# Norms of attention keys computed as 128x512 rows instead of small column tiles

### What is the reference?

```python
def rmsnorm(x, g):
    y = xf * lax.rsqrt(jnp.mean(xf * xf, axis=-1, keepdims=True) + EPS)
    return (y * g.astype(jnp.float32)).astype(x.dtype)
...
    k = jnp.concatenate([k_nope, k_r], axis=-1)
    return rmsnorm(k, k_norm), v
...
        s = jnp.einsum('bqhd,bkhd->bhqk', qi, k).astype(jnp.float32) * scale
        p = jax.nn.softmax(s, axis=-1)
        return jnp.einsum('bhqk,bkhv->bqhv', p.astype(v.dtype), v)
```

### What does the change do?

The key norms are now computed with the squares as the moving data. `pair_wide` (128 x 32: 16 columns for each head of a pair) is the stationary, and pair j writes its sums of squares into partitions 32j to 32j+31 of one 128x512 tile; one more product adds the squares of the rope part, which all heads share. ScalarE takes the root and VectorE the reciprocal of the 128x512 tile (`k_inv`, in space that was free). In `scores` one product of `first_wide` (32 partitions x 128) with the 32 partitions of the pair takes the place of eight products of 128 columns. The queries' rope squares go into free partitions of `q_two_sq`, so that each pair needs one product instead of two, and their sums get a root and a reciprocal of 128x4. In the order of TensorE the key norms go ahead of the rotation of the queries. GpSimd spreads the two constants at the start.

```diff
@@ gpsimd, at the start @@
+            e.wait_ge(S["pack_landed"], 16)
+            for wide_, name in ((pair_wide, "pair"), (first_wide, "first")):
+                n = wide_.shape[1] // 2
+                g.tensor_copy(wide_[:].rearrange("p (k n) -> p k n", k=2), const(name).unsqueeze(2).broadcast_to([P, 2, n]))                    .then_inc(S["wide"], 1)
@@ tensor @@
+            e.wait_ge(S["kr_roped"], 1)
+            e.wait_ge(S["wide"], 2)
+            for j in range(PAIRS):
+                mm(PS[j * STRIP:(j + 1) * STRIP, 0, :], pair_wide[:], ksq[:, j, :], start=True, stop=False, skip_group_check=True)
+            mm(PS[:, 0, :], ones[0:ROPE, 0:1].broadcast_to([ROPE, P]), kr_sq[0:ROPE, :], start=False, stop=True,
+               skip_group_check=True).then_inc(S["k_ss"], 1)
+
             e.wait_ge(S["q_copied"], 1)
             mm(PS[0:ROPE, 1, :], rconst("rot"), qr[0:ROPE, :, :], start=True, stop=True).then_inc(S["q_rot"], 1)
 
-            e.wait_ge(S["kr_roped"], 1)
-            pair = const("pair")
-            for kc in range(KB):
-                ks = slice(kc * P, (kc + 1) * P)
-                mm(PS[:, 0, kc * HEADS:(kc + 1) * HEADS], kr_sq[0:ROPE, ks], ones[0:ROPE, :], start=True, stop=False,
-                   skip_group_check=True)
-                for j in range(PAIRS):
-                    mm(PS[:, 0, kc * HEADS + 2 * j:kc * HEADS + 2 * j + 2], ksq[:, j, ks], pair, start=False, stop=j == PAIRS - 1,
-                       skip_group_check=True)
             for j in range(PAIRS):
-                o = PS[:, 0, KB * HEADS + j:KB * HEADS + j + 1]
-                mm(o, q_two_sq[:, j, :], ones[:, 0:1], start=True, stop=False)
-                ins = mm(o, qr_sq[0:ROPE, 2 * j * QS:2 * (j + 1) * QS], ones[0:ROPE, 0:1], start=False, stop=True)
-            ins.then_inc(S["heads_ss"], 1)
+                ins = mm(PS[:, 2, j:j + 1], q_two_sq[:, j, :], ones[:, 0:1], start=True, stop=True)
+            ins.then_inc(S["q_ss"], 1)
             mod_row(1, 6)
...
                 mm(PS[:, 4 + j % 2, :], qr[0:ROPE, 2 * j:2 * j + 2, :], kr[0:ROPE, :], start=False, stop=True)
-                for kc in range(KB):
-                    for k in range(2):
-                        a = kc * HEADS + 2 * j + k
-                        ins = mm(PS[k * QS:(k + 1) * QS, 6 + j % 2, kc * P:(kc + 1) * P],
-                                 r_heads[:, a:a + 1].broadcast_to([P, QS]), ident, start=True, stop=True)
-                ins.then_inc(S["scores_out"], 1)
+                strip = slice(j * STRIP, (j + 1) * STRIP)
+                mm(PS[:, 6 + j % 2, :], first_wide[strip, :], k_inv[strip, :],
+                   start=True, stop=True).then_inc(S["scores_out"], 1)
...
-            e.wait_ge(S["r_heads"], 1)
+            e.wait_ge(S["k_inv"], 1)
             scores(0)
@@ scalar @@
-            act(qr_sq[0:ROPE, :], PS[0:ROPE, 2, :], ACT.Square).then_inc(S["q_sq"], 1)
+            rope_heads = PS[0:ROPE, 2, :].rearrange("p (j k t) -> p j k t", j=PAIRS, k=2)
+
+            act(q_two_sq[64:64 + ROPE, :, 0:QS], rope_heads[:, :, 0, :], ACT.Square)
+            act(q_two_sq[0:ROPE, :, QS:2 * QS], rope_heads[:, :, 1, :], ACT.Square).then_inc(S["q_sq"], 1)
...
-            e.wait_ge(S["heads_ss"], 1)
-            act(r_heads[:], PS[:, 0, 0:KB * HEADS + PAIRS], ACT.Sqrt, bias=eps[:], scale=1.0 / QH).then_inc(S["heads_rt"], 1)
+            e.wait_ge(S["k_ss"], 1)
+            act(k_inv, PS[:, 0, :], ACT.Sqrt, bias=eps[:], scale=1.0 / QH).then_inc(S["k_rt"], 1)
+            e.wait_ge(S["q_ss"], 1)
+            act(r_heads[:], PS[:, 2, 0:PAIRS], ACT.Sqrt, bias=eps[:], scale=1.0 / QH).then_inc(S["heads_rt"], 1)
@@ vector, behind the rope of the queries @@
+            e.wait_ge(S["k_rt"], 1)
+            v_.reciprocal(k_inv, k_inv).then_inc(S["k_inv"], 1)
             e.wait_ge(S["heads_rt"], 1)
-            v_.reciprocal(r_heads[:], r_heads[:]).then_inc(S["r_heads"], 1)
-            e.wait_ge(S["r_heads"], 1)
-            ch(ts(q_scale[:], r_heads[:, KB * HEADS:], float(QH) ** -0.5, None, ALU.mult))
+            ch(v_.reciprocal(r_heads[:], r_heads[:]))
+            ch(ts(q_scale[:], r_heads[:], float(QH) ** -0.5, None, ALU.mult))
```

More of the change, by code:

```diff
@@ L65 @@
 MODW = P // QUARTERS
+STRIP = P // PAIRS
 def mods(which):
@@ L94 @@
         ("qg", 1), ("kg", 1), ("pools", GROUPS), ("cvw", 3 * NC), ("edge", 2), ("inside", WIN), ("cnt", GROUPS * NT),
-        ("pair", 2), ("fold", ROPE), ("half", HALVES)]
+        ("pair", 2), ("fold", ROPE), ("half", HALVES), ("first", 2)]
 ROPE_PACK = [("qgr", 1), ("kgr", 1), ("rot", ROPE), ("cosk", T), ("sink", T), ("cosq", QS), ("sinq", QS)]
@@ L222, in hybrid_kernel @@
         kr_parts = kr_sq
+        k_inv = ckv_sq[:, 0, :]
         kr_turned = scratch(T)
@@ L233, in hybrid_kernel @@
         qr = scratch(HEADS * QS, "p (h t) -> p h t", h=HEADS)
-        qr_sq = scratch(HEADS * QS)
         qr_turned = scratch(HEADS * QS, "p (h t) -> p h t", h=HEADS)
@@ L251, in hybrid_kernel @@
         r_ckv = sb("r_ckv", [P, KB])
+        pair_wide = sb("pair_wide", [P, STRIP])
+        first_wide = sb("first_wide", [P, 2 * QS])
         r_hq = sb("r_hq", [P, 1])
-        r_heads = sb("r_heads", [P, KB * HEADS + PAIRS])
+        r_heads = sb("r_heads", [P, PAIRS])
         q_scale = sb("q_scale", [P, PAIRS])
@@ L1382 @@
         "fold": fold,
+        "first": (np.arange(P)[:, None] % STRIP == np.arange(2) * (STRIP // 2)).astype(np.float32),
         "half": (np.arange(P)[:, None] % TOK // GT == np.arange(HALVES)).astype(np.float32),
```

### What does the profiler show before the change?

One profiled execution on the slowest core, in us unless ns is written; L12 is line 12 of the kernel. 1 busy time (PEld: TensorE's weight loads), 2 busy tenths in 40 slices (PEclk: granted clock), 3 DMA queues, 4 the chain that ended last, 5 costly groups with the idle time before them and its releaser, 6 DMA issues.

```text
span 541.3 us, 5171 instructions; the slowest of 8 cores (529.2 to 541.3 us)
## 1 busy us (share of the span) xinstructions
PE 397.7 (73%) x1956; PEld 157.4 (29%) x1956; DVE 186.2 (34%) x484; ACT 92.6 (17%) x238; POOL 69.7 (13%) x93
## 2 busy tenths in 40 slices
PE   4658999999798686254777676369976448777694
PEld 2204587656454222010112111022243211111121
DVE  0425110230120335342546662130123756633433
ACT  4200100211222121002111311021012113111111
POOL 3000002000000003011223222000000132332220
PEclk9957955986789788555767787559988855977859
DMA  8999999432169999999999999999999299999992
GB/s 244 339 336 335 337 341 308 153 151 85 70 194 315 343 334 347 343 341 327 334 339 344 341 340 335 327 344 345 334 334 315 105 307 331 341 346 334 346 389 97
DMA packets 23865, 160.66 MB, mean 297 GB/s; under 512 B 3584, under 2 KB 3712, under 8 KB 4896
## 3 DMA queue, kind: packets, MB, share of 16 engines
q1 hardware_dynamic: 14336, 91.12, 49.8%
q0 software_dynamic: 9504, 69.21, 37.6%
HBM read 160.19 MB, written 0.13 MB: 296 GB/s over the span
## 4 chain that ended last, share of the span: by engine, by line
PE 42%; DMA 37%; issue 10%; DVE 5%; ACT 2%; SPq 1%; POOL 0%; POOLq 0%; ACTq 0%; DVEq 0%
DMA ring<-uv,index 31%; PE PS L486 8%; PE PS L465 7%; DMA ring<-mod_t 5%; PE PS L736 5%; PE PS L532 3%; DVE ring L1209 3%; PE PS L580 3%; PE PS L594 2%; PE PS L616 1%; PE PS L630 1%; PE PS L644 1%; PE PS L648 1%; PE PS L643 1%; PE PS L659 1%
## 5 line engine op out<-in xcount | busy, mean ns | idle before, releaser
L736 PE MATMUL PS<-ring,coef 128*34 128x512 f32 (+1 forms) x264 | 101.3, 858 | 95.7 <-ACT coef L940 95.5
L1209 DVE CUSTOM_DVE_ANT_0 ring<-ring,PS 128x1024 f32<-128x1024 f32 x66 | 80.6, 1221 | 132.1 <-DMA ring<-uv,index 107.8
L439 POOL DMA_INDIRECT ring<-uv,index x66 | 62.0, 939 | 370.1 <-DVE index L1159 215.8
L465 PE MATMUL PS<-ring,scol 128*32 128x512 f32 (+1 forms) x448 | 57.9, 648 | 10.3 <-DMA ring<-mod_t 10.3
L727 PE MATMUL PS<-x_rows,pick_row 98*128 98x512 f32 x132 | 63.1, 571 | 0.0
L736 PEld LDWEIGHTS PS<-ring,coef 128*34 128x34 f32 (+1 forms) x264 | 11.4, 128 | 134.1 <-ACT coef L940 132.2
L727 PEld LDWEIGHTS PS<-x_rows,pick_row 98*128 98x128 f32 x132 | 26.3, 248 | 81.0 <-issue 67.6
L936 ACT ACTIVATE gelus<-dots 128x1 f32<-128x1 f32 x66 | 13.4, 203 | 199.8 <-DVE dots L1209 199.7
L465 PEld LDWEIGHTS PS<-ring,scol 128*32 128x32 f32 x448 | 13.6, 122 | 40.7 <-issue 18.9
L486 PE MATMUL PS<-big,xf 128*34 128x512 f32 x96 | 21.0, 593 | 0.0
L940 ACT ACTIVATE coef<-gelus,gateT 128x1 f32<-128x1 f32 x66 | 19.4, 295 | 2.1
(11 more groups left out here) (220 smaller groups left out, 364.1 us busy)
## 6 DMA issues: line engine op xcount, KB each, us to landing
ring<-mod_t SPq DMA_DIRECT2D x48, 1024.0 KB, 16.8
big<-cin_t SPq DMA_DIRECT2D x12, 1024.0 KB, 28.0
ring<-wq_t SPq DMA_DIRECT2D x8, 1024.0 KB, 12.1
ring<-win_t SPq DMA_DIRECT2D x4, 1024.0 KB, 33.2
ring<-wout_t SPq DMA_DIRECT2D x4, 1024.0 KB, 6.7
ring<-cout_t SPq DMA_DIRECT2D x4, 1024.0 KB, 18.7
big<-xa_in SPq DMA_DIRECT2D x4, 584.0 KB, 8.4
big<-qb_w SPq DMA_DIRECT2D x1, 1152.0 KB, 32.5
```

The costliest lines, as they stand in the source:

```text
L439: g.indirect_dma_start(ring[slot][:], None, uv[layer], bass.IndirectOffsetOnAxis(ap=index[:, group, col:col + 1], axis=0))\
L465: ins = mm(PS[g * MODW:(g + 1) * MODW, 3, 0:n], scol[:, c, :], w[:, i, g, :], start=c == 0, stop=c == NC - 1)
L736: ins = mm(PS[64 * h:64 * h + count, 2, :], band[:, NT - 1 - t:NT - 1 - t + count], ring[TOKEN_AT[n][0]][:, D + h * HALF:D + (h + 1) * HAL ...
L1209: v_.tensor_tensor_reduce(out=first, in0=first, in1=PS[:, b:b + 2, :].rearrange("p b t -> p (b t)"), scale=1.0, scalar=0.0, op0=ALU.mult, ...
```

### How fast was the old version?

| what | before |
|---|---|
| time, median of 3 runs | 547.02 us (542.53 to 561.42) |
| time of the profiled execution | 543.14 us |
| its span, slowest core | 541.3 us |
| spans of the eight cores | 529.2 to 541.3 us |
| mean granted TensorE clock, cores | 0.759 to 0.776 |
| PE, DVE, ACT, POOL busy | 73%, 34%, 17%, 13% |
| HBM read | 160.19 MB, 296 GB/s over the span |

### Faster or slower?

New time over old: 0.9885, so faster.

The changed kernel took 539.35 us (median of 4 runs, 537.04 to 542.16) against 547.16 us (median of 4); the ratio is 0.9885, 95% interval 0.9837 to 0.9933, so 1.2% or about 6 us less. Measured again later, in other runs, it took 539.28 us against 542.97 us (medians of 13 and 17), ratio 0.9909 (0.987 to 0.9948), about 5 us less. In some executions the cores of one die show a lower clock than the others and the time is some per cent longer; medians here count these executions, ratios leave them out.

The account below looks back on a forecast made before the run. TensorE alone was taken to set the pace: 8.0 us gained at the scores, 1 us off for the clock, 543.1 less 7 is 536. As the earlier median stood above the profiled execution, it predicted 537.5 us, range 532 to 545.

Parts of the forecast that it names:

- The start of the scores: First score product after norms and modulation tiles: start near 124.1 us instead of 132.1, 8.0 us gained.
- The strips: Key norms on TensorE: four strips side by side in 1.06 us plus rope product 1.06 us, 2.1 us for 8.2.
- The order on VectorE: Before the scores: key reciprocal of 3.3 us stands behind the rope of the queries, ending near 124.1 us.
- The DMA engines: Where the change acts: nearly idle, ring slots come free only as TensorE uses them; no DMA in chain to 180 us.
- The wait: TensorE before the scores: ready near 123.9 us, key reciprocal done near 124.1, so the wait is nearly hidden.
- The clock: Granted clock, which may fall elsewhere after the change: 1 us taken off the gain.
- strongest way to end slower: Clock falls in the wait; scores, turns, values and tiles run at half level: 550 us; slower by over 2%: 0.03.
- The spread: Key norms spread in the scores: cost unchanged, 1.02 us of small products against 1.06 us for one of 512 columns.
- Carried to the end: Behind the scores: no DMA in chain up to 180 us, TensorE releases later weights, so the whole rest moves forward.
- the forecast of 7 us less: Whole kernel: 8.0 us gained at the scores, 1 us off for the clock; 543.1 less 7 is 536 us.

### Why was the prediction right?

Main cause. The kernel became 1.2% faster (ratio 0.9885, and 0.9909 in a second measurement) since TensorE, which alone paces this stage, reaches the score products earlier: 17.0 us behind the rotation of the keys instead of 25.0 on five cores and 22.9 on three, so 7.2 us in the mean. The new key norms took 1.9 us instead of 8.2. About 5 us of that reach the end of the stage, since two effects that the forecast had missed or underrated work against each other: a wait that brings TensorE's clock down, and products that run side by side. Both were shown by taking them away. With only the query part of the change (one product for each pair's query norms instead of two) the stage was 2.1 us shorter, which by difference leaves some 3 us of the 5 to the keys; the times (ratio 0.9928, 0.9895 to 0.9961) are too wide to separate the two parts.

The start of the scores: forecast 8.0 us earlier, measured 8.0 on the core that the forecast argued from, and 5.8 to 6.0 on the three cores where the clock fell later before the change. There the old key norms took 5.7 us (core 0) and not 8.2: eight instructions of them took 0.98 us at the full clock and 1.80 at the half. The strips ran side by side as forecast: four products of 512 columns in 0.86 us, the rope product 1.05. The order on VectorE, rope and then a reciprocal of 3.3 us, was as forecast too, 3.33 us. The DMA engines, called nearly idle, were busy for 0.25 of the stretch up to the scores and 0.51 of the next; the chain has none of their work there, so the sum is not touched.

The wait: forecast "nearly hidden", 0.2 us; measured 2.60 us. The forecast took the query products and the two modulation tiles at 2.0 and 3.2 us, from rows of the kernel before. Those rows stood, but for the last half microsecond, in a stretch where the granted clock was 0.50 (118 to 131.6 us on that core). In the kernel after the clock was full there and they took 0.98 us (120.26 to 121.24) and 1.9 us. TensorE was ready earlier than forecast, while the chain over VectorE kept its length, so the start of the scores was right though the wait was not.

The clock: forecast 1 us off the gain, this term was mis-sized. Behind the 2.6 us wait the granted clock was 0.51 from the first score product to the first turn, where it was 1.00 before the change on that core (three others met the half clock for some 4 us there), and the half clock lasted 20 to 24 us in one piece. The scores to the first turn took 13.4 us in the mean instead of 10.3. With the wait filled by products whose results nobody uses, the scores started at the same moment but ran almost wholly at the full clock, and the stage was 4.9 us shorter. Timed side by side, the ratio to the kernel before was 0.9823 (0.9787 to 0.986) with the wait filled and 0.9909 (0.987 to 0.9948) without, a difference of 4.7 us. With the reciprocal left out, and the wait with it, the stage was 8.0 us shorter, 2.6 us of them ahead of the scores, and the kernel took 528.59 us. So the wait costs about 4.7 us through the clock, besides its own 2.6. The Trainium skill, "TensorE: Matmul & The Clock Gate", section "HAM oscillation — how this bites in real kernels", describes this for waits on DMA: between bursts of matmuls they let the gate throttle the array again, and the next burst starts cold. The trace agrees on that, here with a wait of 2.6 us for VectorE and the clock at 0.51 behind it.

The forecast's strongest way to end slower, 550 us, was this mechanism, and it did happen. Its price, 14 us, was wrong: it forgot that the kernel before spent 23.9 us of the same stage at the half clock, 13.7 of them on the norms and the tiles behind them on the slowest core. After the change it was 25.6 us in the mean, and with the wait filled 13.2. The clock's price shows in the products: from the first score product to the first turn TensorE was busy 10.5 us, and 5.8 with the wait filled, for the same products. That is 4.7 us.

The spread: forecast as unchanged, 1.06 us for one wide product against 1.02 for eight small ones; this step failed in the kernel's favour. For pairs 1 to 3 the new product reads partitions 32 to 127 and the rope product 0 to 31, and the two run at the same time (0.62 and 0.42 us for both where there were 1.05 and 1.02). With all pairs put on partitions 0 to 31 the stage was 5.1 us longer and the whole gain was gone, ratio 0.9997 (0.996 to 1.0033); a part of the 5.1 us is the half clock, which then lasted 30.7 us of the stage. The Trainium skill says the same in "TensorE: Matmul & The Clock Gate", section "Part 3: Packing small matmuls — row/col tiling": products on different row groups of the array overlap.

Carried to the end: forecast, and so it was, as far as the times can tell. The 4.6 us between the stages of the changed kernel and of the one with the filled wait were 4.7 us in their times, each ratio good to some 2 us, though the gathers of the stages behind make up 29% of the chain that ended last. The transfers of the ring follow TensorE's use of its slots.

The sum: in the mean over cores 7.2 us to the scores, then 3.1 us back up to the first turn, 2.6 us won over the turns and values, 1.6 us back in the output projection (which now meets the half clock for 3.4 us, in the runs without the wait as well). The stage went from 71.0 to 65.8 us, 5.2 us, beside 6.3 and 4.9 us by the two ratios. That the forecast of 7 us less came so near is in part luck: a missed gain covered for most of a missed loss.

### What carries over to other kernels?

Read the granted clock beside every duration that goes into a sum: rows taken at the half clock make a part look longer than it will be at the full clock, and hide the wait that comes up behind it. A new wait of a few microseconds on TensorE in a stage without other gaps can cost more in the products behind it than in itself; products of no use in the gap, which took 4.7 us off here, are worth a trial, and so is useful work moved there, which was not tried. Where two small products follow each other, each over 32 partitions, put their operands on different groups of 32.

### What was not expected of the hardware?

That more work on TensorE makes a stage shorter: six extra instructions (2.42 us) in a wait of 2.6 us took 4.9 us off it. And in these two kernels the clock behaves almost the same on all cores, relative to the program: before the change all eight spent 23.9 us of the stage at the half clock, in two pieces of 13.7 and 10.2 us, and after it the fall came on all eight within about a microsecond of the start of the scores. With the query part alone it did not: the stage took 63.8 us on one core and 70.8 on others, with 10.2 to 27.3 us of it at the half clock.
